# Sums of squares in two column halves, and another order of PSUM banks, in a four-layer decoder trunk

**Trace summary.** The page is one execution under the profiler, slowest core; times in us unless marked ns, Lnnn a source line. Parts: engine busy times, 40 slices in busy tenths (PEclk is TensorE's granted clock), DMA queues, the critical chain, the costliest instruction groups (busy, mean ns, idle before and its releaser), DMA issues.

```text
span 3234.3 us, 67262 instructions; the slowest of 8 cores (3229.1 to 3234.3 us)
## 1 busy us (share of the span) xinstructions
PE 3143.7 (97%) x24608; PEld 1789.9 (55%) x24608; DVE 1723.8 (53%) x2781; ACT 1469.4 (45%) x2317; POOL 183.7 (6%) x214
## 2 busy tenths in 40 slices
PE   6999999999999999999999999999999999999998
PEld 4666447444766644744475654564447665465443
DVE  4588314653568722564357872256344886236635
ACT  3488416322268832631227882353132887244213
POOL 0000000000000000000000000000010000000000
PEclk9999999999999999999999999999999999999999
DMA  7635233324553432223454532333245444333235
GB/s 182 123 85 96 51 40 40 40 29 57 107 105 86 92 59 40 38 30 40 59 117 100 101 70 48 40 40 40 36 63 136 82 98 81 40 40 40 27 40 143
DMA packets 414540, 224.92 MB, mean 70 GB/s; under 512 B 174736, under 2 KB 404496, under 8 KB 414224
## 3 DMA queue, kind: packets, MB, share of 16 engines
q0 software_dynamic: 216608, 109.36, 26.8%
q1 hardware_dynamic: 197616, 111.26, 12.4%
HBM read 296.37 MB, written 33.55 MB: 102 GB/s over the span
## 4 chain that ended last, share of the span: by engine, by line
PE 83%; ACT 5%; DVE 5%; issue 5%; DMA 1%; DVEq 0%; ACTq 0%; POOL 0%; SPq 0%; POOLq 0%
PE ps L236 83%; ACT arena L596 5%; DVE arena L836 3%; DVE arena L862 1%; DMA arena<-w_in 1%; DMA arena<-x 0%; DVE arena L915 0%; DVEq L840 0%; POOL arena L1166 0%; DVEq L948 0%; DVE arena L912 0%; ACTq L693 0%; ACTq L690 0%; ACTq L600 0%; DVEq L1282 0%
## 5 line engine op out<-in xcount | busy, mean ns | idle before, releaser
L236 PE MATMUL ps<-arena 128*128 128x512 bf16 (+5 forms) x24608 | 3143.7, 293 | 78.3 <-ACT arena L596 38.8
L236 PEld LDWEIGHTS ps<-arena 128*128 128x128 bf16 (+1 forms) x24608 | 1789.9, 101 | 1431.9 <-issue 170.4
L596 ACT ACTIVATE arena<-ps 128x512 bf16<-128x512 f32 (+4 forms) x1600 | 1094.9, 707 | 1477.1 <-PE ps L236 1385.8
L836 DVE TENSOR_TENSOR arena<-ps,arena 128x512 bf16<-128x512 f32 (+2 forms) x768 | 518.9, 689 | 796.0 <-PE ps L236 743.0
L836 DVE TENSOR_TENSOR arena<-arena 128x1024 bf16<-128x1024 bf16 (+4 forms) x1000 | 584.3, 592 | 326.9 <-ACT arena L596 299.6
L596 ACT ACTIVATE arena<-arena 128x512 bf16<-128x512 f32 (+2 forms) x432 | 258.9, 628 | 170.9 <-DVE arena L836 126.4
L1166 POOL DMA_DIRECT2D arena<-w_in x144 | 126.4, 880 | 1955.3 <-PE ps L236 1954.4
L836 DVE TENSOR_TENSOR ps<-ps,arena 128x512 f32<-128x512 f32 x128 | 79.8, 692 | 129.6 <-PE ps L236 129.6
L862 DVE SCALAR_TENSOR_TENSOR arena<-arena 128x512 bf16<-128x512 f32 (+1 forms) x160 | 108.0, 747 | 5.3 <-ACT arena L596 5.3
L912 DVE CAST arena<-ps 128x512 bf16<-128x512 f32 x128 | 88.3, 690 | 32.6 <-PE ps L236 29.9
L880 DVE CAST arena<-ps 128x512 bf16<-128x512 f32 x64 | 43.9, 687 | 113.5 <-PE ps L236 113.5
(11 more groups left out here) (11 smaller groups left out, 34.1 us busy)
## 6 DMA issues: line engine op xcount, KB each, us to landing
arena<-w_in POOLq DMA_DIRECT2D x144, 512.0 KB, 7.4
arena<-vd SPq DMA_DIRECT2D x256, 192.0 KB, 4.1
vd<-arena SPq DMA_DIRECT2D x128, 192.0 KB, 2.1
arena<-w_o POOLq DMA_DIRECT2D x32, 512.0 KB, 5.9
arena<-vd SPq DMA_DIRECT2D x32, 384.0 KB, 6.7
arena<-x SPq DMA_DIRECT2D x8, 1024.0 KB, 12.8
arena<-w_pb POOLq DMA_DIRECT2D x16, 512.0 KB, 5.9
arena<-w_pa POOLq DMA_DIRECT2D x16, 512.0 KB, 5.9
```

Source lines behind the costliest of these rows:

```text
L236: return eng.matmul(out, lhsT=lhsT, rhs=rhs, start=start, stop=stop, skip_group_check=True)
L596: return eng.activation(out=out, in_=in_, func=func, scale=scale)
L836: return eng.tensor_tensor(out=out, in0=a, in1=b, op=op)
```

**Timings so far.**

| | before |
|---|---|
| time, median of 3 runs | 3236.47 us (3235.24 to 3237.83) |
| span of the profiled execution, slowest core | 3234.3 us (cores 3229.1 to 3234.3) |
| TensorE matmul busy | 3143.7 us (97%) |
| TensorE weight load busy (beside matmuls) | 1789.9 us (55%) |
| VectorE busy | 1723.8 us (53%) |
| ScalarE busy | 1469.4 us (45%) |
| TensorE waits for ScalarE's L596 | 38.8 us in 36 waits, the longest 16.5 |
| TensorE waits for VectorE's L836 | 26.3 us in 38 waits, the longest 1.1 |
| chain that ended last | TensorE 83%, ScalarE 5%, VectorE 5%, issue 5% |

**Reference program.**

```python
D_MODEL = 1024; BATCH = 8; SEQ = 2048; DEPTH = 4

def rmsnorm(x, g):
    xf = x.astype(jnp.float32)
    y = xf * lax.rsqrt(jnp.mean(xf * xf, axis=-1, keepdims=True) + EPS)
    return (y * g.astype(jnp.float32)).astype(x.dtype)

def chunked_spatial_gating(u, v, w_s, b_s, g_v):
    v = rmsnorm(v, g_v)
    vc = v.reshape(Bn, S // CHUNK, CHUNK, A_GROUPS, A_GROUP_DIM)
    w = jnp.where(causal[None], w_s, 0).astype(v.dtype)
    mixed = jnp.einsum('gts,bcsgd->bctgd', w, vc) + b_s.T[None, None, :, :, None]
    return u * mixed.reshape(Bn, S, A_WIDTH)

for layer in range(DEPTH):
    h = rmsnorm(x, g_norm[layer])
    a_u, a_v, a_gate, q, k, v, b_gate, gate_logits = jnp.split(h @ w_in[layer], splits, axis=-1)
    y_a = chunked_spatial_gating(gelu(a_u), gelu(a_v), w_s[layer], b_s[layer], g_v[layer]) * silu(a_gate)
    y_b = dilated_attention(q, k, v) * silu(b_gate)
    g_a, g_b = jnp.split(sigmoid(gate_logits), 2, axis=-1)
    x = x + (g_a * (y_a @ w_proj_a[layer]) + g_b * (y_b @ w_proj_b[layer])) @ w_out[layer]
return rmsnorm(x, g_final)
```

**Modification.** It does three things. A sum of squares is made by sixteen matmuls in place of eight: each channel tile's 512 positions go in two halves of 256 columns, each with 64 columns of ones, one half to PSUM partitions 0 to 63 and the other to 64 to 127 of the same bank columns. Variance and logarithm then work on 128x256 in a tile of their own (`LNV`, two of them, with a wait before reuse), and four exponentials of 64x256 write the full 128x512 `RSTD`. In branch A's second part u, g and m take the two sets of four banks in turn, so m(g) follows g(g) in its banks and no longer u(g+1); the merge behind it starts in the other set, and so do the bank sets of the later layers. In layers 1 to 3 the first value groups start in banks 6 and 7 in place of 4 and 5.

```diff
--- before.py
+++ after.py
@@ -60,6 +60,7 @@
         t = self.top
         self.SQ = [[self.at(vy + (i * 8 + ct) * 1024, [512], BF16) for ct in range(8)] for i in range(2)]
         self.RSTD = [self.at(vy + 16384 + i * 2048, [512], F32) for i in range(4)]
+        self.LNV = [self.at(vy + 24576 + i * 1024, [256], F32) for i in range(2)]
         self.VST = [self.at(t + i * 1536, [4, 192], BF16) for i in range(6)]
         self.PT = [self.at(t + i * 2048, [2, 512], BF16) for i in range(NPT)]
         self.DD = self.at(t + 12288, [512], F32)
@@ -255,7 +256,9 @@
         begin(("stat", l, s), bank)
         for ct in range(8):
             eng.wait_ge(sem["sq"][s % 2], (l * 2 + s // 2) * 8 + ct + 1)
-            i = mm(ps[bank][:, :], m.ONES, m.SQ[s % 2][ct], ct == 0, ct == 7)
+            for h in range(2):
+                i = mm(ps[bank][64 * h:64 * h + 64, 0:256], m.ONES[:, 0:64], m.SQ[s % 2][ct][:, 256 * h:256 * h + 256],
+                       ct == 0, ct == 7)
         end(("stat", l, s), i)
 
     bankset = [0]
@@ -275,7 +278,7 @@
                 v_weights[2 * half:2 * half + 2] = [acquire(), acquire()]
             if half == 0 and i % 4 == 0:
                 eng.wait_ge(sem["ht"], (l * 4 + i // 4 + 1) * 8)
-            bank = 4 + n % 4
+            bank = 4 + (n + (2 if l else 0)) % 4
             begin(("v", l, half, i), bank)
             for j in range(2):
                 for ct in range(8):
@@ -504,15 +507,17 @@
 
         def a2_u(g):
             w = a2_weight("u", g)
+            bs = next_banks()
             for s in range(4):
-                project(("u", l, g, s), s, w, (g % 2) * 128, s)
+                project(("u", l, g, s), bs + s, w, (g % 2) * 128, s)
             if g % 2:
                 release()
 
         def a2_g(g):
             w = a2_weight("g", g)
+            bs = next_banks()
             for s in range(4):
-                project(("g", l, g, s), 4 + s, w, (g % 2) * 128, s)
+                project(("g", l, g, s), bs + s, w, (g % 2) * 128, s)
             if g % 2:
                 release()
 
@@ -520,13 +525,14 @@
             if g == 0:
                 eng.wait_ge(sem["vn"], 48 * (l + 1))
                 eng.wait_ge(sem["wsm"], l + 1)
+            bs = next_banks()
             for s in range(4):
-
-                begin(("m", l, g, s), s)
+                begin(("m", l, g, s), bs + s)
                 for c4 in range(4):
-                    ins = mm(ps[s][:, c4 * 128:(c4 + 1) * 128], m.VN[:, g, s * 4 + c4, :], m.WSM[:, g, :], True, True)
+                    ins = mm(ps[bs + s][:, c4 * 128:(c4 + 1) * 128], m.VN[:, g, s * 4 + c4, :], m.WSM[:, g, :], True, True)
                 end(("m", l, g, s), ins)
 
+        bankset[0] = 0
         a2_u(0)
         a2_g(0)
         for g in range(8):
@@ -535,11 +541,10 @@
             a2_m(g)
             if g < 7:
                 a2_g(g + 1)
-        bankset[0] = 4
 
         def ya_ready():
             for s in range(4):
-                eng.wait_ge(sem["evac"][s], v.evac["m", l, 7, s])
+                eng.wait_ge(sem["evac"][v.bank["m", l, 7, s]], v.evac["m", l, 7, s])
 
         merge("ma", ya_ready)
 
@@ -616,9 +621,13 @@
         rs, n = m.RSTD[s], l * 4 + s
         key = ("stat", l, s)
         eng.wait_ge(sem["evac"][v.bank[key]], v.evac[key])
-        act(rs, rs, AF.Ln).then_inc(sem["lnv"], 1)
+        ln = m.LNV[s % 2]
+        act(ln, ln, AF.Ln).then_inc(sem["lnv"], 1)
         eng.wait_ge(sem["lnv"], n + 1)
-        act(rs, rs, AF.Exp, -0.5).then_inc(sem["rstd"], 1)
+        for h in range(2):
+            for r in range(2):
+                ins = act(rs[64 * r:64 * r + 64, 256 * h:256 * h + 256], ln[64 * h:64 * h + 64, :], AF.Exp, -0.5)
+        ins.then_inc(sem["rstd"], 1)
 
     def v_rows(l, n0, n1):
         for n in range(n0, n1):
@@ -842,7 +851,9 @@
 
     def variance(l, s):
         bank = result(("stat", l, s))
-        eng.tensor_scalar(out=m.RSTD[s], in0=ps[bank][:, :], scalar1=1.0 / D, scalar2=EPS,
+        if l * 4 + s >= 2:
+            eng.wait_ge(sem["rstd"], l * 4 + s - 1)
+        eng.tensor_scalar(out=m.LNV[s % 2], in0=ps[bank][:, 0:256], scalar1=1.0 / D, scalar2=EPS,
                           op0=ALU.mult, op1=ALU.add).then_inc(sem["evac"][bank], 1)
 
     def norm(l, s, c0=0, c1=8):
```

**Estimate beforehand.** TensorE, busy for 97% of the span, was taken to set the time; 6 (mixing) + 2 (value groups) - 1 (later layers' banks) + 13 (sums) = 20 us less gave 3216 us, range 3208 to 3233.

**Effect.** Faster: a run takes 0.64% less time than it did.

The kernel with the change takes 3217.69 us (median), against 3236.47 us measured before it; the ratio is 0.9936 with a 95% interval of 0.9919 to 0.9953, so 15 to 26 us went.

The account below looks back on a forecast made before the run.

Parts of the forecast that it names:

- the mixing's term: Value mixing, seven steps per layer: the fourth group's 0.22 us waits for ScalarE's GELU in bank 3 go, about 6 us.
- The sums side by side: Sums of squares: column halves stream side by side, each sum 0.88 us less, some 15 of 20 on TensorE's path, 13 us.
- the likelier of two readings: Sums: halves run side by side, 13 us; the other reading, one after the other at no extra cost, leaves 3229 us.
- The norm behind the sums: Norm after each sum: half-width variance and logarithm, and four exponentials for one, about cancel.
- The first value groups: First value groups behind the norms: their waits for VectorE to empty bank 4, 2.2 us in all, go.
- The later layers' bank sets: Layers 1 to 3: banks now start where layer 0's do, whose stretch is 0.28 us longer, plus 0.8 us.
- The way to the slower side: Sums: halves run in turn with uncovered weight loads, each sum about 1 us longer, near 3244 us; slower given 0.08.

**Why the forecast of 3216 us held, and which of its terms did not.**

The kernel went from 3236.5 to 3217.7 us, a ratio of 0.9936 (0.9919 to 0.9953), inside the forecast range of 3208 to 3233. The main cause is double, in two nearly equal parts. The sums in two column halves, put into the old kernel alone, give 0.9973 (0.9958 to 0.9988), about 9 us. The two sets of banks for u, g and m, put in alone, give 0.9972 (0.9960 to 0.9983), about 9 us as well. The product of both is 0.9945; the 2.6 us of the first value groups' banks make it 0.9937. That the total came out 1.7 us from the forecast was luck in part: the mixing's term was 3.6 us too small and the sums' 4 us too large.

**The mixing's waits: right mechanism, too small.** At each step between two mixings TensorE waited 0.22 us for ScalarE to empty a bank, and the forecast took this recorded idle time, 28 times, 6 us. With the two sets of banks alone the step fell from 15.10 to 14.70 us, by 0.39 to 0.40 us. The starts in the old trace show the same, without use of where a matmul ends: at such a wait the next matmul of 128 columns starts 0.443 us behind the last, where in a stream it is 0.056, so 0.387 us are lost. The profile gives a matmul of 128 columns 219 ns in the mean and one of 512 columns 379, where in a stream they follow each other by 56 and 216 ns. The difference, 0.16 us, overlaps with the neighbour as long as the queue flows and is lost at a stop, and the record counts it as busy. The Trainium skill (TensorE: Matmul & The Clock Gate, Single matmul latency) puts a lone warm matmul at (398 + N) / 2.4 ns, which is 379 ns for 512 columns and 219 ns for 128. The trace has the same figures, but the ends in a profile are modelled, so this agreement is no measurement of its own; the starts are.

Not all of 28 times 0.387, 10.8 us, stayed: operation against operation in the traces before and after, the four layers' mixing took 9.6 us less. The forecast let VectorE be done with a bank some 6 us ahead. That holds at each step but not behind the last mixing of a layer, where the first product that reads branch A's result now waits for VectorE (TensorE of the kernel after, core 4):

```profile
666.10 10.09 PE L237 MATMUL ps<-arena 128*128 128x512 bf16 x45 [0.22 <-DVE arena L845]
```

This wait was not there before the change. It stands in all four layers on all eight cores, with the banks alone as well, and by the starts costs 0.37 to 0.38 us each time, 1.5 us in all. That leaves 9.3 us; the other 0.3 us of the 9.6 are not explained.

**The sums side by side: right mechanism, too large.** The forecast took half of 1.77 us for 15 sums, 13 us, and called it the likelier of two readings, since no row of the old kernel showed two halves at once. They do run at once: the second variance follows the first by 0.88 us where it had been 1.73. With both halves sent to the same 64 partitions, all else in TensorE's queue alike, it was 1.75 us again and the kernel took 3227.2 us. The old trace held a hint in its single records: the attention's matmuls on 64 rows and 128 columns start in pairs 3 to 4 ns apart, with 52 to 64 ns to most of the next pairs, where matmuls on all rows are 56 ns apart. Two things made the term smaller. A stretch of sums pays for entering and leaving: the first of a pair takes 1.07 us and not 0.88, so a pair and the group behind it take 3.70 us where half of two sums would leave 3.45, and a sum saves 0.74 us and not 0.88. The weight loads show the gap (kernel after; start, us, weight loads, idle time before them):

```profile
3175.49 1.67 PEld L237 LDWEIGHTS ps<-arena 128*64 128x64 bf16 x32 [0.42 <-issue]
...
3177.36 13.49 PEld L237 LDWEIGHTS ps<-arena 128*128 128x128 bf16 x64 [0.20 <-issue]
```

Weights of the other width are not loaded ahead as the others are, neither into the stretch nor out of it: their first load stands 0.42 us behind the load before it at the entry and 0.20 us at the exit, where loads for matmuls of 512 columns stand 0.12 us apart in a stream (98 ns long, 216 ns from start to start). In the pace this costs about 0.20 us at the entry (1.07 against 0.88) and 0.02 at the exit (1.75 against 1.73). The Trainium skill (TensorEngine Tiling (Array Packing), Key Properties) says that a change of the tiling mode drains TensorE and that tiles load and multiply independently. The late loads fit the first, and the second shows in two halves' matmuls that start 3 ns apart (813.444 and 813.447 us). And only the 12 sums between layers lie on TensorE's path, 6 pairs at 1.48 us, 8.9 us. The four of layer 0 bring nothing beyond the scatter of the cores. The last four bring 1.5 us and lose 1.4 again in the norm behind them.

**The norm behind the sums does not cancel.** The forecast let a half-width variance and logarithm pay for four exponentials in place of one. They don't where nothing else runs beside them. The last norm before and after the change (VectorE's variance, ScalarE's logarithm and exponentials, VectorE's norm):

```profile
3223.30 0.68 DVE L845 TENSOR_SCALAR arena<-ps 128x512 f32<-128x512 f32 x1
3224.08 1.35 ACT L596 ACTIVATE arena<-arena 128x512 f32<-128x512 f32 x2 [2.56 <-DVE arena L845]
3225.61 5.39 DVE L862 SCALAR_TENSOR_TENSOR arena<-arena 128x512 f32<-128x512 f32 x8 [1.62 <-ACT arena L596]
```

```profile
3205.51 0.41 DVE L856 TENSOR_SCALAR arena<-ps 128x256 f32<-128x256 f32 x1
3206.02 2.20 ACT L601 ACTIVATE arena<-arena 128x256 f32<-128x256 f32 x5 [2.29 <-DVE arena L856]
3208.39 5.39 DVE L873 SCALAR_TENSOR_TENSOR arena<-arena 128x512 f32<-128x512 f32 x8 [2.46 <-ACT arena L601]
```

From variance to norm 3225.61 - 3223.30 = 2.31 us became 3208.39 - 3205.51 = 2.88. Two ScalarE operations of about 0.63 us became five of 0.415: half the elements are not half the time. Between layers other work covers this. At the end of the program it lies on the chain, and 1.4 of the last sums' 1.5 us were given back there, which the forecast had half seen in counting 15 sums and not 20.

**The first value groups: right, a little small.** The value groups are the next layer's projection behind the sums. The old trace had them wait 0.72 us at each of three layers for bank 4:

```profile
803.77 34.05 PE L236 MATMUL ps<-arena 128*128 128x512 bf16 x157
838.54 21.73 PE L236 MATMUL ps<-arena 128*128 128x256 bf16 x182 [0.72 <-DVE arena L836]
```

After the change TensorE runs through this place in one piece of 58.52 us, and the waits of that shape are 0.0. Taken from what a stretch between layers gained, 3.84 us, less two pairs of sums at 1.48, this is 0.88 us a layer, 2.6 us in all against the forecast's 2.2. The starts in the old trace agree: 1.10 us from matmul to matmul at this wait, 0.216 in a stream. It is again the recorded 0.72 and 0.16 of refilling. This part was not run alone.

**The later layers' bank sets: right.** The forecast read from the old chain that the set which layer 0 begins its gate groups with costs 0.28 us more, and that layers 1 to 3 would now pay it: +0.28, +0.28 and +0.26 us in the traces, +0.25, +0.23 and +0.33 with the mixing's banks alone.

**The way to the slower side** that the forecast named, halves one after the other with uncovered weight loads at about 3244 us, did not come: even with both halves in the same partitions, so that none overlap, the half matmuls follow each other every 109 ns, and the kernel took 3227.2 us.

**What to carry to other kernels.**

When a wait of TensorE is to be priced, add to its recorded idle time the difference between the mean duration of one matmul and its spacing in a stream, here 0.16 us: a wait of 0.22 us was worth 0.39. Then ask which engine is next: of 28 such waits taken away, four came back as waits for VectorE. A product with all-equal weights can run as two column halves side by side, best if neighbours in the queue go to different halves; other products with at most 64 output partitions should be open to it too, but none was run here. Reckon 0.2 us for entering such a stretch, so keep the halves together in few long ones. And look at what reads the halves: two ScalarE operations on the whole took 1.35 us and five on halves 2.20, which matters where no other work covers them.

**What the runs showed of the hardware that was not expected.**

TensorE starts matmuls for the two column halves out of the queue's order, by the starts that the trace records. With eight matmuls of one half queued ahead of eight of the other, the other half's first started at 809.254 us, ahead of the first half's sixth (809.357), seventh (809.466) and eighth (809.576). The Trainium skill (TensorE: Matmul & The Clock Gate, The mechanism) says that matmuls start and end strictly in program order; across column halves this run shows otherwise for the starts, and the measurement decides. The two sums of a pair took 1.53 and 0.94 us in that kernel, and 1.07 and 0.88 with the halves alternating in the queue; with both halves in the same partitions, where none overlapped, they took 1.93 and 1.75.
